# One written order for a whole step of a three-mixer decoder trunk, in place of two evenly woven phases

### What is the reference?

```
h = adaLN(RMSNorm(x), c)                       # shift and scale from c
p = h @ W_in                                   # 1024 -> 3456 columns
y = concat[RG-LRU(p), HGRN2(p), RWKV-7(p)] * beta   # 256 + 384 + 384 channels
x = x + gate1(c) * (y @ W_out)
h = adaLN(RMSNorm(x), c)
x = x + gate2(c) * SwiGLU(h)                   # hidden width 2816
```

### Which lines change?

The order of a step is written out as one string of 160 letters, a letter for a tick: A `ab`, C `ci`, S `scan`, a `a2`, b `b2`, c `cp`, o `out`, n `n2`, x `norm`. `places` turns it into a position for each tick of each thread, and `merged` takes such a list in place of an interval. Steps 1 to 7 and 9 to 15 are now woven in one call over all threads; `am` is spread over the second half. Steps 0 and 8 keep two calls (there is no scan yet, and in step 8 the feed-forward's last products run in the first), but use the same string, cut to the letters that they have. The order of the weights follows the string too. Six waits are added where the border had kept two users of a buffer or a bank apart.

```diff
-STEP2 = {"norm": (0.0, 0.5), "n2": (0.45, 1.0)}
+THREADS = {"A": "ab", "C": "ci", "S": "scan", "a": "a2", "b": "b2", "c": "cp", "o": "out", "n": "n2", "x": "norm"}
+ORDER = (
+    "AACACASSSSACCSSSCSSSSSSSSSSSSSSCSSSSCSSSACSASCSASSCSCAxSASSCASCSASCSSSSSbSASCCSbAbSSxCSbxSbxnabxobob"
+    "boaxbbaobxxbnaocxbnoboabbxnbnoocanxaboobnncbnnnaocccaaoobbbb"
+)
+
+def places(order):
+
+    at = {}
+    for i, c in enumerate(order):
+        at.setdefault(THREADS[c], []).append((i + 0.5) / len(order))
+    return at
+
+STEP = places(ORDER)
+STEP["am"] = (0.5, 1.0)
+
+STEP1, STEP2 = places([c for c in ORDER if c in "ACS"]), places([c for c in ORDER if c not in "ACS"])
...
 def merged(names, spans={}):
-    at = {n: spans.get(n, (0.0, 1.0)) for n in names}
-    return [n for _, n in sorted(((at[n][0] + (k + 0.5) / TICKS[n] * (at[n][1] - at[n][0]), n) for n in names for k in range(TICKS[n])), key=lambda x: x[0])]
+    def place(n, k):
+        at = spans.get(n, (0.0, 1.0))
+        return at[k] if len(at) == TICKS[n] else at[0] + (k + 0.5) / TICKS[n] * (at[1] - at[0])
+    return [n for _, n in sorted(((place(n, k), n) for n in names for k in range(TICKS[n])), key=lambda x: x[0])]
...
-                order += projection_order(s, 0, ("ab", "ci"))
+                order += projection_order(s, 0, ("ab", "ci"), STEP1)
...
@@ pe_n2
                         pe.wait_ge(*b_act.of("v12", s + 2))
+                        if s % NTB < NTB - 3:
+                            pe.wait_ge(*n_act.of("ln", s + 3))
@@ tensor_program (scalar_program and vector_program alike)
-                else:
-                    weave(ab=pe_ab(pe, s), ci=pe_ci(pe, s), scan=pe_scan(pe, s - 1))
...
-                    weave(STEP2, a2=pe_a2(pe, s), b2=pe_b2(pe, s), cp=pe_cp(pe, s), out=pe_out(pe, s - 1), n2=pe_n2(pe, s - 2), norm=pe_norm(pe, s + 1))
+                    weave(STEP, ab=pe_ab(pe, s), ci=pe_ci(pe, s), scan=pe_scan(pe, s - 1), a2=pe_a2(pe, s), b2=pe_b2(pe, s), cp=pe_cp(pe, s), out=pe_out(pe, s - 1), n2=pe_n2(pe, s - 2), norm=pe_norm(pe, s + 1))
...
@@ act_n2
+        beside = s % NTB < NTB - 3
+        if beside:
+            act.wait_ge(*n_pe.of(s + 3, 3))
         act.wait_ge(*o_dve.of(s, 7))
...
+        if beside:
+            act.wait_ge(*n_dve.of(s + 3, 1))
         act.wait_ge(*n_pe.of("ffn", s, 3))
@@ act_ab
+        if s % NTB:
+            act.wait_ge(*b_dve.of("qq", s - 1))
         act.wait_ge(*p_pe.of(s, 10))
@@ act_cp
+        act.wait_ge(*c_act.of("ex", s))
         act.copy(flat(GAM).unsqueeze(2), EX[:, :, 64:65]).then_inc(*c_act.up("gam", s))
@@ dve_ab
+        if s:
+            dve.wait_ge(*a_dve.of("y", s - 1))
         dve.wait_ge(*a_act.of("xa", s))
```

More of the change, by code:

```diff
@@ L243, in weight_order @@
             elif l < L - 1:
-                order += projection_order(l * NTB + NTB, q, ("d", "ab", "ci"))
+                order += projection_order(l * NTB + NTB, q, ("d", "ab", "ci"), STEP1)
     return order
@@ L953, in tensor_program @@
                 if s == 0:
-                    weave(ab=pe_ab(pe, s), ci=pe_ci(pe, s))
+                    weave(STEP1, ab=pe_ab(pe, s), ci=pe_ci(pe, s))
                 elif s == s0:
-                    weave(d=pe_d(pe, q0 - 1), ab=pe_ab(pe, s), ci=pe_ci(pe, s))
-                else:
-                    weave(ab=pe_ab(pe, s), ci=pe_ci(pe, s), scan=pe_scan(pe, s - 1))
+                    weave(STEP1, d=pe_d(pe, q0 - 1), ab=pe_ab(pe, s), ci=pe_ci(pe, s))
                 if s == s0:
@@ L961, in tensor_program @@
                 elif s == s0 + 1:
-                    weave(STEP2, a2=pe_a2(pe, s), b2=pe_b2(pe, s), cp=pe_cp(pe, s), out=pe_out(pe, s - 1), norm=pe_norm(pe, s + 1))
+                    weave(STEP, ab=pe_ab(pe, s), ci=pe_ci(pe, s), scan=pe_scan(pe, s - 1), a2=pe_a2(pe, s), b2=pe_b2(pe, s), cp=pe_cp(pe, s), out=pe_out(pe, s - 1), norm=pe_norm(pe, s + 1))
                 elif s < s0 + NTB - 1:
-                    weave(STEP2, a2=pe_a2(pe, s), b2=pe_b2(pe, s), cp=pe_cp(pe, s), out=pe_out(pe, s - 1), n2=pe_n2(pe, s - 2), norm=pe_norm(pe, s + 1))
+                    weave(STEP, ab=pe_ab(pe, s), ci=pe_ci(pe, s), scan=pe_scan(pe, s - 1), a2=pe_a2(pe, s), b2=pe_b2(pe, s), cp=pe_cp(pe, s), out=pe_out(pe, s - 1), n2=pe_n2(pe, s - 2), norm=pe_norm(pe, s + 1))
                 else:
-                    weave(STEP2, a2=pe_a2(pe, s), b2=pe_b2(pe, s), cp=pe_cp(pe, s), out=pe_out(pe, s - 1), n2=pe_n2(pe, s - 2))
+                    weave(STEP, ab=pe_ab(pe, s), ci=pe_ci(pe, s), scan=pe_scan(pe, s - 1), a2=pe_a2(pe, s), b2=pe_b2(pe, s), cp=pe_cp(pe, s), out=pe_out(pe, s - 1), n2=pe_n2(pe, s - 2))
             s = s0 + NTB - 1
@@ L1400, in scalar_program @@
                 if s == 0:
-                    weave(ab=act_ab(act, s), ci=act_ci(act, s))
+                    weave(STEP1, ab=act_ab(act, s), ci=act_ci(act, s))
                 elif s == s0:
-                    weave(d=act_d(act, q0 - 1), ab=act_ab(act, s), ci=act_ci(act, s))
+                    weave(STEP1, d=act_d(act, q0 - 1), ab=act_ab(act, s), ci=act_ci(act, s))
                     act.wait_ge(*f_pe.of("d", q0 - 1, 7, 2))
-                else:
-                    weave(ab=act_ab(act, s), ci=act_ci(act, s), scan=act_scan(act, s - 1))
                 if s == s0:
@@ L1409, in scalar_program @@
                 elif s == s0 + 1:
-                    weave(STEP2, a2=act_a2(act, s), b2=act_b2(act, s), cp=act_cp(act, s), out=act_out(act, s - 1), norm=act_norm(act, s + 1))
+                    weave(STEP, ab=act_ab(act, s), ci=act_ci(act, s), scan=act_scan(act, s - 1), a2=act_a2(act, s), b2=act_b2(act, s), cp=act_cp(act, s), out=act_out(act, s - 1), norm=act_norm(act, s + 1))
                 elif s < s0 + NTB - 1:
-                    weave(STEP2, a2=act_a2(act, s), b2=act_b2(act, s), cp=act_cp(act, s), out=act_out(act, s - 1), n2=act_n2(act, s - 2), norm=act_norm(act, s + 1))
+                    weave(STEP, ab=act_ab(act, s), ci=act_ci(act, s), scan=act_scan(act, s - 1), a2=act_a2(act, s), b2=act_b2(act, s), cp=act_cp(act, s), out=act_out(act, s - 1), n2=act_n2(act, s - 2), norm=act_norm(act, s + 1))
                 else:
-                    weave(STEP2, a2=act_a2(act, s), b2=act_b2(act, s), cp=act_cp(act, s), out=act_out(act, s - 1), n2=act_n2(act, s - 2))
+                    weave(STEP, ab=act_ab(act, s), ci=act_ci(act, s), scan=act_scan(act, s - 1), a2=act_a2(act, s), b2=act_b2(act, s), cp=act_cp(act, s), out=act_out(act, s - 1), n2=act_n2(act, s - 2))
             s = s0 + NTB - 1
@@ L1897, in vector_program @@
                 if s == 0:
-                    weave(ab=dve_ab(dve, s), ci=dve_ci(dve, s))
+                    weave(STEP1, ab=dve_ab(dve, s), ci=dve_ci(dve, s))
                     dve_state(dve, l)
                 elif s == s0:
-                    weave(d=dve_d(dve, q0 - 1), ab=dve_ab(dve, s), ci=dve_ci(dve, s))
+                    weave(STEP1, d=dve_d(dve, q0 - 1), ab=dve_ab(dve, s), ci=dve_ci(dve, s))
                     dve_state(dve, l)
-                else:
-                    weave(ab=dve_ab(dve, s), ci=dve_ci(dve, s), scan=dve_scan(dve, s - 1))
                 if s == s0:
@@ L1907, in vector_program @@
                 elif s == s0 + 1:
-                    weave(STEP2, a2=dve_a2(dve, s), b2=dve_b2(dve, s), cp=dve_cp(dve, s), out=dve_out(dve, s - 1), norm=dve_norm(dve, s + 1), **dve_background(dve, s))
+                    weave(STEP, ab=dve_ab(dve, s), ci=dve_ci(dve, s), scan=dve_scan(dve, s - 1), a2=dve_a2(dve, s), b2=dve_b2(dve, s), cp=dve_cp(dve, s), out=dve_out(dve, s - 1), norm=dve_norm(dve, s + 1), **dve_background(dve, s))
                 elif s < s0 + NTB - 1:
-                    weave(STEP2, a2=dve_a2(dve, s), b2=dve_b2(dve, s), cp=dve_cp(dve, s), out=dve_out(dve, s - 1), n2=dve_n2(dve, s - 2), norm=dve_norm(dve, s + 1), **dve_background(dve, s))
+                    weave(STEP, ab=dve_ab(dve, s), ci=dve_ci(dve, s), scan=dve_scan(dve, s - 1), a2=dve_a2(dve, s), b2=dve_b2(dve, s), cp=dve_cp(dve, s), out=dve_out(dve, s - 1), n2=dve_n2(dve, s - 2), norm=dve_norm(dve, s + 1), **dve_background(dve, s))
                 else:
-                    weave(STEP2, a2=dve_a2(dve, s), b2=dve_b2(dve, s), cp=dve_cp(dve, s), out=dve_out(dve, s - 1), n2=dve_n2(dve, s - 2), **dve_background(dve, s))
+                    weave(STEP, ab=dve_ab(dve, s), ci=dve_ci(dve, s), scan=dve_scan(dve, s - 1), a2=dve_a2(dve, s), b2=dve_b2(dve, s), cp=dve_cp(dve, s), out=dve_out(dve, s - 1), n2=dve_n2(dve, s - 2), **dve_background(dve, s))
             s = s0 + NTB - 1
```

### What did one profiled run look like?

The page is one execution under the profiler, slowest core; times in us unless marked ns, Lnnn a source line. Parts: engine busy times, 40 slices in busy tenths (PEclk is TensorE's granted clock), DMA queues, the critical chain, the costliest instruction groups (busy, mean ns, idle before and its releaser), DMA issues.

```text
span 2845.3 us, 57912 instructions; the slowest of 8 cores (2812.7 to 2845.3 us)
## 1 busy us (share of the span) xinstructions
PE 2290.9 (81%) x24096; PEld 1473.4 (52%) x24096; DVE 1456.9 (51%) x2866; ACT 1187.1 (42%) x2503; POOL 483.8 (17%) x912
## 2 busy tenths in 40 slices
PE   1666877877877799979996777787787769999998
PEld 0455665655655344534444666665665634454443
DVE  3287687687687332212115767666666732222222
ACT  1355566566565122112214646656656622222321
POOL 0410210210211122211231110110110112222200
PEclk9778988988988899989997988998898989999999
DMA  7964443543444677972584342342242356797521
GB/s 194 212 201 144 153 149 116 161 146 119 160 132 115 182 159 161 204 196 74 124 212 134 99 123 84 93 131 97 79 135 83 86 141 126 140 219 241 164 91 59
DMA packets 175284, 401.19 MB, mean 141 GB/s; under 512 B 18608, under 2 KB 79664, under 8 KB 175024
## 3 DMA queue, kind: packets, MB, share of 16 engines
q0 software_dynamic: 84960, 235.46, 33.1%
q1 hardware_dynamic: 88912, 157.83, 17.7%
q10 hardware_dynamic: 1152, 4.19, 0.4%
HBM read 355.47 MB, written 94.90 MB: 158 GB/s over the span
## 4 chain that ended last, share of the span: by engine, by line
PE 61%; DVE 15%; DMA 10%; ACT 10%; issue 2%; SPq 0%; POOL 0%; DVEq 0%; POOLq 0%; ACTq 0%
PE PS L69 61%; DVE BIG L84 7%; ACT BIG L72 6%; DMA wbf<-w_in_bf 3%; DVE BIG L90 3%; DMA w_in_bf<-wbf 3%; ACT BIG L75 2%; DVE BIG L93 2%; DMA BIG<-ada_w 2%; ACT HBF L72 1%; DVE XO L90 1%; DMA XN<-xend 1%; DMA XN<-h 1%; ACT L72 1%; DVE XN L84 1%
## 5 line engine op out<-in xcount | busy, mean ns | idle before, releaser
L69 PE MATMUL PS<-BIG,wbf 128*128 128x512 bf16 x3168 | 704.0, 381 | 21.2 <-DVE BIG L84 15.4
L69 PE MATMUL PS<-BIG 64*64 64x64 bf16 (+3 forms) x12256 | 403.0, 204 | 203.8 <-ACT BIG L75 126.0
L84 DVE TENSOR_TENSOR BIG<-BIG,PS 128x384 bf16<-128x384 bf16 (+2 forms) x400 | 241.2, 621 | 594.0 <-PE PS L69 516.9
L69 PEld LDWEIGHTS PS<-BIG,wbf 128*128 128x128 bf16 x3168 | 307.2, 98 | 388.2 <-DVE BIG L84 15.9
L69 PE MATMUL PS<-HBF,wbf 128*128 128x256 bf16 x3456 | 446.1, 286 | 64.3 <-DMA wbf<-w_in 33.8
L69 PEld LDWEIGHTS PS<-BIG 64*64 64x64 bf16 (+1 forms) x12256 | 295.0, 113 | 384.3 <-ACT BIG L75 155.4
L1978 POOL DMA_DIRECT2D wbf<-w_in_bf x378 | 202.9, 537 | 1255.7 <-PE PS L69 1170.3
L69 PEld LDWEIGHTS PS<-HBF,wbf 128*128 128x128 bf16 x3456 | 336.4, 102 | 139.4 <-DMA wbf<-w_in 42.7
L72 ACT ACTIVATE BIG<-PS 128x512 f32<-128x512 f32 (+1 forms) x304 | 162.2, 551 | 577.3 <-PE PS L69 577.2
L84 DVE TENSOR_TENSOR BIG<-BIG 128x192 f32<-128x192 f32 (+4 forms) x560 | 299.5, 566 | 48.1 <-ACT BIG L72 31.4
L75 ACT CAST BIG<-PS 128x384 bf16<-128x384 f32 (+2 forms) x448 | 186.3, 441 | 232.7 <-PE PS L69 227.4
(11 more groups left out here) (87 smaller groups left out, 2153.0 us busy)
## 6 DMA issues: line engine op xcount, KB each, us to landing
wbf<-w_in_bf POOLq DMA_DIRECT2D x378, 256.0 KB, 3.3
BIG<-ada_w SPq DMA_DIRECT2D x88, 512.0 KB, 4.5
xmid<-XO SPq DMA_DIRECT2D x16, 1024.0 KB, 5.0
wbf<-w_in POOLq DMA_DIRECT2D x54, 256.0 KB, 6.1
w_in_bf<-wbf POOLq DMA_DIRECT2D x54, 256.0 KB, 6.1
XN<-xend SPq DMA_DIRECT2D x12, 1024.0 KB, 7.1
wbf<-wg POOLq DMA_DIRECT2D x44, 256.0 KB, 4.8
wbf<-wu POOLq DMA_DIRECT2D x44, 256.0 KB, 5.6
```

Of the source, the lines that this page charges most:

```text
L69: return self.go(self.e.matmul(*a, **k))
L84: return self.go(self.e.tensor_tensor(*a))
```

### How fast was the old version?

| | |
|---|---|
| median of 3 runs | 2840.22 us (2838.0 to 2846.15) |
| the profiled execution | 2846.95 us |
| span of its slowest core (core 3) | 2845.3 us (cores: 2812.7 to 2845.3) |
| PE busy | 2290.9 us (81%), 24096 matmuls |
| DVE busy | 1456.9 us (51%) |
| ACT busy | 1187.1 us (42%) |
| chain that ended last | PE 61%, DVE 15%, DMA 10%, ACT 10% |

### What was predicted before the run?

PE is busiest (81%) but idles some 22 to 25 us a step; layer 0's second phase is nearly full on DVE, layer 1's a three-engine chain. Layer 1 -8.1, layer 0 -4.5, seven steps each: -88, to 2752 us; range 2685 to 2845.

### Did it help?

The edit saved 2.9% of the run time.

The changed kernel takes 2760.81 us (median of 4 runs, 2742.13 to 2776.21) beside 2840.14 for the kernel before: a ratio of 0.9714, 95% interval 0.9644 to 0.9785. Measured again beside the last experiments it is 0.9721 (0.9676 to 0.9767). In some executions one die ran disturbed; the ratios leave these out, and of the fifth experiment's kernel a single execution is left.

A forecast was written before the change was run, and what follows sets the result against it.

The forecast's parts named there:

- The sum of -88 us: Steps 1 to 7 and 9 to 15: seven steps of each layer together save 88 us.
- S0 to S51, 54 us: Scan's first to last tick: 47.1 us of work, 1.7 for weights and 5 of short waits, 54 us a step.
- The 5 us of short waits: Scan stretch: short waits stay as in the first phase before, 5 us a step (bounds 0 and 10).
- rival (a): No short waits in the scan stretch (49 us): steps 90.8 us in layer 1, 97.3 in layer 0, about 2682; chance 0.13.
- Weights' wait, 1.7 us a step: PE's idle time for weights stays 1.7 us a step (bounds 0 and 5), the residual stream starting later.
- S51 to A0, layer 1, 33 us: Scan's last tick to the next projections: 24.8 us of ACT at 79% filling, then head sums, 33 us.
- Rival (c): Tail after the scan does not shrink and the ten groups stand bare: +42, about 2882; chance 0.14.
- Ten groups, 8.8 us: Ten projection groups ahead of the scan take 8.8 us and cover DVE's tail.
- Layer 0, S51 to S0, 48.3 us: Scan's last tick to the next scan's first: DVE's 43.05 us at 93%, plus 2 for a late row, 48.3 us.
- Steps 0 and 8, 0 us: The layers' first steps, keeping their phases in the new relative order: bounded by -10 and +10, taken as 0.
- Rival (b), the clock: PE's clock falls in the bare scan: +5 us a step, +70, gain shrinks to -18, 2822; chance 0.1.
- Signs: Right: steps about 96 and 102 us, no 2.2 us second-tick wait, 53 table loads; wrong: layer 0 gaining as much as layer 1.

The follow-up runs named there:

- the last experiments: Changed kernel with residual stream held until behind the bare levels and modulation products later: 0.9417 of before; the same with both layers' first steps evenly woven again: 0.9403.
- the fifth experiment: Changed kernel with the residual stream held back until the projection groups behind the bare levels (group 23): profiled execution 2704.86 us, no interval.
- the second experiment: Changed kernel with the residual stream (stores of xmid and h, residual reload) held back on SP until the tenth projection group is done: 0.9645 of before.
- The step of the twelfth: Changed kernel with two projection groups moved into the middle of the bare levels and the residual stream held until behind group 23: 0.961 of before.

### Why the prediction came out as it did, point by point

The sum of -88 us was near the -79 measured, and the mechanism (an open border, a bare scan, ten groups over DVE's tail) is what the runs show; the sizes of its parts were not. By medians over the cores (their ends went from 2830 to 2745, -85), the seven whole steps of layer 1 gave -83 (predicted -57), those of layer 0 -20 (predicted -31), and the rest took +15 (predicted 0). That these errors nearly cancel, and the forecast lands 9 us from the median, is luck.

- *S0 to S51, 54 us.* Too long: 47 at the median, and 52.9 in the step 11 shown, with weights late inside it. S0 to S8 is 9.5 to 10.8 where weights are on time (10.7 predicted), S8 to S28 14.3 (15.2), S28 to S51 22.6 (21.2). The 5 us of short waits, kept from the first phase as it was, are the mis-sized term: the bare scan has none beyond these stretches. This is rival (a)'s condition, and layer 1 is near its step (91.2; (a) had 90.8), layer 0 is not (104.4; 97.3).
- *Weights' wait, 1.7 us a step.* It is 4.2, near the upper bound of 5. The step that was wrong: "that now comes after PE has gone on to the projections" was true, and did not help. In step 4 PE starts the ten groups at 480.35 and the stream leaves SP at 483.86, but POOL issues seven loads from 481.93 to 487.17, as slots come free; they share the DMA engines with the stream, and PE waits for weights at the eighth, ninth and tenth group. The sign said to look for, waits of over 3 us inside the ten groups, is met in layer 0 by the sum of a step's waits (0.25, 1.41 and 2.43 us in step 3).
- *S51 to A0, layer 1, 33 us.* 30.4 in step 11, 28 to 32 in the others: ACT fills the stretch to 92% (28.05 of 30.40), not the 79% of before. With the border put back it is 39: the open border is what fills it. Rival (c) falls (41 us was its point).
- *Ten groups, 8.8 us.* 8.81 and 8.86 of PE's time, in 10.9 to 13.1 us with the wait for weights. That they cover DVE's tail is shown by the run that puts the scan first.
- *Layer 0, S51 to S0, 48.3 us.* 54.7 from S51 of step 3 to S0 of step 4 (41.6 + 13.1). The wait for the first row came as said (2.05 us). DVE's load was summed too low: 46.4 us (38.22 + 8.19) in place of 43.05. Two things were not in the sum: the modulation products stood ahead of work that PE waits for (10.3 us of PE's waits), and PE's ten groups, late for weights, then kept DVE idle for 5.27 us before S0. Moving the products by 13 places gave 5.7 us a step back. The sign "S51 to A0 over 41 us" is just met in this layer (41.6).
- *Steps 0 and 8, 0 us.* Step 8 lost some 7, inside the bound of 10; step 0 shows no loss once the ten groups ahead of S0 are taken off. Most of the remaining 8 us of the +15 lies in the scans behind steps 7 and 15, longer by 3 to 4 us of some 185; why was not tried.
- *Rival (b), the clock.* It happens, in 23 of the 72 steps, near its price for the levels (2 us): there S8 to S28 takes 17.0 us at the median (14.7 to 18.7) in place of 14.3, 0.9 us a step on the mean of all. So the sign "a clock of 0.50 in the bare levels" is met in these steps. "PE still works 1.5 of 2.47 us and has no long wait" was no protection. The Trainium skill (TensorE: Matmul & The Clock Gate, HAM oscillation) tells of a clock that falls where matmuls wait for DMA. The step of the second experiment shown above agrees in part: its wait of 1.60 us for weights lies 8 us ahead of the fall, and the pause of 1.83 us just ahead of it is not for weights. The step of the twelfth does not agree: there it falls with no wait for DMA, and none of 1 us, between S0 and S12.
- *Signs.* No wait at the second tick, 53 table loads, and layer 0 gaining less than layer 1 came as said; steps of 91 and 104 us in place of 96 and 102.

### What carries over to other kernels?

When an order is rewritten, the gain may need all its parts: here neither the open border nor the bare scan shortened the whole alone (what each gave in layer 1 it lost in layer 0), so a part tried by itself says little about the whole. Put work that covers a wait where the wait is, and then look what else starts at that moment: ten loads beside a 2.5 MB stream cost 2.5 us a step in waits for weights. One wait on SP's queue gave that back and more, once it stood far enough on; a little earlier it only moved the collision into the scan. An engine that is full in a stretch is not only a sum: which of its tasks stand ahead of the ones others wait for was worth as much as what it idled.

### What did the hardware show beyond that?

A 256 KB weight load takes 3.6 us at the median and 7.4 beside the residual stream, whose last megabyte then takes 17 to 18 us. The same stream, put beside a chain of small products, came with pauses of PE of 2.2 us at the median for which the profile has no releaser, each ending 2.2 to 3.0 us after a transfer of instructions began. And TensorE's clock fell to 1.2 GHz behind a stretch in which PE was busy 4.59 of 6.00 us, with 64-wide products and no wait of 1 us or more, and was back at 2.4 GHz by the end of two projection groups (3.08 us).
